# State-space scan: per-head differences on VectorE, wide exponentials on ScalarE, step size as a factor of the tokens on GpSimd

### Which function is being tuned?

```python
a_cs = jnp.cumsum(dt * a_head.reshape(SSD_G, e), axis=2)
seg = a_cs[:, :, :, None] - a_cs[:, :, None, :]
decay = jnp.exp(jnp.where(lower, seg, -jnp.inf))
xdt = x * dt[..., None]
cb = jnp.einsum('bclgn,bcsgn->bclsg', cmat, bmat)
y_diag = jnp.einsum('bclsge,bcsgep->bclgep', cb[..., None] * decay, xdt)
...
chunk_states = jnp.einsum('bclgn,bclge,bclgep->bcgepn', bmat, decay_end, xdt)
...
y_off = jnp.einsum('bclgn,bcgepn,bclge->bclgep', cmat, s_in, jnp.exp(a_cs))
```

### What does the change do?

- The minimum and the subtraction of the own sum become one instruction per head and direction on VectorE: 8 of 128 columns per tile instead of 2 of 512. The own sum is read from SBUF (`dts`), not from PSUM.
- ScalarE takes one exponential of 512 columns per direction, without bias; ln(dt) is gone.
- dt is multiplied into the turned tokens for both directions by GpSimd (`xdt`, 3 instructions of 512 elements per half group), and TensorE reads `xdt` instead of `xtok`. `xdt` lies in the raw slots of `sow0` and `sow1`, so the low parts of these are made before the scan (`sow0` by GpSimd, `sow1` by VectorE), and `sow3` and `sow4` are loaded after it. In the scan GpSimd makes only the low part of `sow2`, in the last four half groups.
- The first rows are fetched when the convolutions are done, not after z. The projections z14 and z15 come behind the first turning of tokens.

```diff
-    add(numbered("xs", XCH) + numbered("z", XCH))
+    add(numbered("xs", XCH) + numbered("z", XCH - 2))
...
-    add(turned(0) + states(0))
+    add(turned(0) + [f"z{XCH - 2}", f"z{XCH - 1}"] + states(0))
...
-SOW_AT = {9: "sow3", 16: "sow4", 23: "sow5"}
+SOW_AT = {23: "sow5"}
...
             sp.wait_ge(acs_out, 16)
-            taken(sp, JOB["z15"])
+            sp.wait_ge(conv_out, 24)
             fetch_rows(0)
...
+            finished(sp, JOB[f"y{2 * SSD_G - 1}_{TILES - 1}"])
+            load(AT["sow3"])
+            load(AT["sow4"])
...
+            def stepped_x(hg, t):
+
+                pool.wait_ge(lo_done, SPLIT_NO["sow1" if hg % 2 else "sow0"] + 1)
+                taken(pool, JOB[f"xt{hg}_1"])
+                if hg >= 2:
+                    finished(pool, JOB[f"y{hg - 2}_{TILES - 1}"])
+                pool.tensor_tensor(
+                    xdt[hg % 2][:, :, t, :].rearrange("p r (h d) -> p r h d", h=4),
+                    xtok[:, hg % 2, t, :].rearrange("p (h d) -> p h d", h=4).unsqueeze(1).to_broadcast([P, 2, 4, 64]),
+                    dt4[:, t, :, 4 * hg:4 * hg + 4].unsqueeze(3).to_broadcast([P, 2, 4, 64]),
+                    ALU.mult).then_inc(xdt_ready, 1)
...
                     weighted_x(hg + 1, 1)
-                for i in range(3 * hg // 2, 3 * (hg + 1) // 2):
-                    low_step(SPLIT_NO["sow0"] + i // LOW_STEPS, i % LOW_STEPS)
+                    for t in range(TILES):
+                        stepped_x(hg + 1, t)
+                if hg == LOW_STEPS:
+                    pool.wait_ge(lo_done, SPLIT_NO["sow2"])
+                if hg >= LOW_STEPS:
+                    low_step(SPLIT_NO["sow2"], hg - LOW_STEPS)
...
-                        act.wait_ge(seg_clamped, 2 * n + dr + 1)
-                        for i in range(4):
-                            h = dr * 32 + 4 * hg + i
-                            part = seg[:, n % SEGS, dr, i * P:(i + 1) * P]
-                            ins = act.activation(part, part, ACT.Exp,
-                                                 bias=bias3[:, t, h:h + 1], scale=1.0)
-                        ins.then_inc(seg_exp, 1)
+                        act.wait_ge(seg_formed, 2 * n + dr + 1)
+                        act.activation(seg[:, n % SEGS, dr, :], seg[:, n % SEGS, dr, :],
+                                       ACT.Exp).then_inc(seg_exp, 1)
...
-            def clamped(n):
+            def differences(n):
...
                 for dr in range(2):
-                    h = dr * 32 + 4 * hg
-                    dve.tensor_tensor(seg[:, n % SEGS, dr, :].rearrange("p (h l) -> p h l", h=4),
-                                      rowb[:, n % ROWS, dr, :].rearrange("p (h l) -> p h l", h=4),
-                                      acs_at[t][:, h:h + 4].unsqueeze(2).to_broadcast([P, 4, P]),
-                                      ALU.min).then_inc(seg_clamped, 1)
+                    for i in range(4):
+                        own = dts[:, 5, 64 * t + 32 * dr + 4 * hg + i:64 * t + 32 * dr + 4 * hg + i + 1]
+                        ins = dve.tensor_scalar(seg[:, n % SEGS, dr, i * P:(i + 1) * P],
+                                                rowb[:, n % ROWS, dr, i * P:(i + 1) * P], own, own,
+                                                ALU.min, ALU.subtract)
+                    ins.then_inc(seg_formed, 1)
...
-                            terms.append((p_, xtok[:, hg % 2, t, i * 64:(i + 1) * 64],
+                            terms.append((p_, xdt[hg % 2][:, dr, t, i * 64:(i + 1) * 64],
```

More of the change, by code:

```diff
@@ L65 @@
 LOW_STEPS = 4
-TINY = 1e-36
 CBM_BANK = 6
@@ L447, in build @@
         pf = mk.put("pf", [512])
-        xw = mk.put("xw", [4, 256])
-        seg = mk.put("seg", [SEGS, 2, 512])
+        rowb = mk.put("rowb", [ROWS, 2, 512])
         dskip = [mk.put("dskip0", [P]), mk.put("dskip1", [P]),
-                 nc.alloc_sbuf_tensor_at("dskip2", [P, P], F32, offset=dts_at)]
+                 nc.alloc_sbuf_tensor_at("dskip2", [P, P], F32, offset=dts_at + 7 * TILES * 64 * 4)]
+        xdt = [raw[:, AT[name] % RAW, 0:2 * TILES * 256].rearrange("p (d t c) -> p d t c", d=2, t=TILES)
+               for name in ("sow0", "sow1")]
         mh = Map(low, free)
-        rowb = mh.put("rowb", [ROWS, 2, 512])
+        seg = mh.put("seg", [SEGS, 2, 512])
+        xw = mh.put("xw", [4, 256])
         xtok = mh.put("xtok", [2, TILES, 256])
@@ L473, in build @@
         cbm = [bank[CBM_BANK + dr][:, 0:NTOK].rearrange("p (t l) -> p t l", t=TILES) for dr in range(2)]
-        acs_at = [bank[CBM_BANK][:, NTOK:NTOK + 64], bank[CBM_BANK][:, NTOK + 64:], bank[CBM_BANK + 1][:, NTOK:NTOK + 64]]
         dec_at = [bank[CBM_BANK + 1][:, NTOK + 64 + 32 * dr:NTOK + 96 + 32 * dr] for dr in range(2)]
@@ L546, in build @@
             sem("pf_out"))
-        seg_clamped, seg_exp, seg_masked, row_exp, ce_ready, dskip_ready, y_ready = (
-            sem("seg_clamped"), sem("seg_exp"), sem("seg_masked"), sem("row_exp"), sem("ce_ready"),
+        seg_formed, seg_exp, seg_masked, row_exp, ce_ready, dskip_ready, y_ready = (
+            sem("seg_formed"), sem("seg_exp"), sem("seg_masked"), sem("row_exp"), sem("ce_ready"),
             sem("dskip_ready"), sem("y_ready"))
@@ L552, in build @@
         stores, log_done = sem("stores"), sem("log_done")
+        xdt_ready = sem("xdt_ready")
         def v(name, i=0, n=None):
@@ L818, in _ @@
             moe(0)
-            low_to("zw7")
+            low_to("sow0")
             taken(pool, JOB[f"comb0_{KC - 1}"])
@@ L837, in weighted_x @@
                             wdt3[:, t, h:h + 4].unsqueeze(2).to_broadcast([P, 4, 64]), ALU.mult).then_inc(xw_ready, 1)
+            dt4 = dts[:, 0, :].rearrange("p (t r h) -> p t r h", t=TILES, r=2)
+            def stepped_x(hg, t):
[8 more added lines that the diff above has]
+                    ALU.mult).then_inc(xdt_ready, 1)
             pool.wait_ge(wdt_ready, 1)
@@ L843, in _ @@
             weighted_x(0, 1)
+            for t in range(TILES):
+                stepped_x(0, t)
             for hg in range(2 * SSD_G):
@@ L1279, in _ @@
             act.dma_start(acs_dram, acsT[0:64, :]).then_inc(acs_out, 16)
-            act.wait_ge(dt_by_dve, 3)
-            act.activation(dts[:, 7, :], dts[:, 7, :], ACT.Ln).then_inc(dt_by_act, 1)
             conv_step(6)
@@ L1288, in _, with gate_out @@
             conv_step(24)
[L1289 to L1296, removed]
+            def gate_out(c):
+                n = JOB[f"z{c}"]
+                finished(act, n)
+                took(act.activation(z[:, c, :], bk(n)[:, 0:NTOK], ACT.Silu), n)
+            for i in range(7):
+                split_to(f"zw{i + 1}" if i < 6 else "sow0")
+                gate_out(2 * i)
+                gate_out(2 * i + 1)
+            split_to("sow1")
             def turned_out(hg):
@@ L1306, in turned_out @@
                     act.wait_ge(xw_ready, 4 * (hg - 1))
-                    finished(act, JOB[f"y{hg - 2}_2"])
+                    act.wait_ge(xdt_ready, TILES * (hg - 1))
                 out_of(f"xt{hg}_0", (xtok[:, hg % 2, 0:2, :],
@@ L1318, in skip_weights, with third_high @@
                                    scale=v("ssd_d", 2 * hg + c, 1)).then_inc(dskip_ready, 1)
-            bias3 = dts[:, 7, :].rearrange("p (t d) -> p t d", t=TILES)
+            def third_high(i):
+                q = SPLIT_NO["sow2"]
+                if i == 0:
+                    act.wait_ge(raw_in[AT["sow2"] % RAW], 16 * (AT["sow2"] // RAW + 1))
+                w = slice(i * PIECE // LOW_STEPS, (i + 1) * PIECE // LOW_STEPS)
+                ins = act.copy(whi[:, q % SPL, w], raw[:, AT["sow2"] % RAW, w])
+                if i == LOW_STEPS - 1:
+                    ins.then_inc(hi_done, 1)
+            skip_weights(0)
+            gate_out(XCH - 2)
+            finished(act, JOB["z15"])
             turned_out(0)
-            skip_weights(0)
-            act.wait_ge(dt_by_dve, 4)
+            gate_out(XCH - 1)
+            exp_and_log()
             for hg in range(2 * SSD_G):
@@ L1327, in _ @@
                     for dr in range(2):
-                        act.wait_ge(seg_clamped, 2 * n + dr + 1)
-                        for i in range(4):
-                            h = dr * 32 + 4 * hg + i
-                            part = seg[:, n % SEGS, dr, i * P:(i + 1) * P]
-                            ins = act.activation(part, part, ACT.Exp,
-                                                 bias=bias3[:, t, h:h + 1], scale=1.0)
-                        ins.then_inc(seg_exp, 1)
+                        act.wait_ge(seg_formed, 2 * n + dr + 1)
+                        act.activation(seg[:, n % SEGS, dr, :], seg[:, n % SEGS, dr, :],
+                                       ACT.Exp).then_inc(seg_exp, 1)
                     if t < TILES - 1:
-                        act.wait_ge(seg_clamped, 2 * (n + 1) + 2)
+                        act.wait_ge(seg_formed, 2 * (n + 1) + 2)
                         for dr in range(2):
@@ L1347, in _ @@
```

(33 more changed lines are left out.)

### What does the profiler show before the change?

The page is one execution under the profiler, slowest core; times in us unless marked ns, Lnnn a source line. Parts: engine busy times, 40 slices in busy tenths (PEclk is TensorE's granted clock), DMA queues, the critical chain, the costliest instruction groups (busy, mean ns, idle before and its releaser), DMA issues.

```text
span 1166.4 us, 16830 instructions
## 1 busy us (share of the span) xinstructions
PE 1056.7 (91%) x5726; PEld 827.6 (71%) x5726; DVE 672.9 (58%) x1123; ACT 643.9 (55%) x1152; POOL 317.9 (27%) x269
## 2 busy tenths in 40 slices
PE   5899998999899999998799999968767989999997
PEld 1685753447766788886599999957656975788885
DVE  1532763434346999995566630077666134798994
ACT  2614433436235878885565543398765324588880
POOL 0520910003102000002436565366655610200000
PEclk9899999999998999999899999988988999899999
DMA  9643527992149999985323333576550303999983
GB/s 385 227 187 144 198 108 306 423 421 101 72 146 354 411 410 411 411 357 216 118 76 109 133 121 109 171 191 187 154 140 10 144 1 136 381 412 409 411 319 126
DMA packets 86366, 266.71 MB, mean 229 GB/s; under 512 B 7328, under 2 KB 39584, under 8 KB 73248
## 3 DMA queue, kind: packets, MB, share of 16 engines
q1 hardware_dynamic: 78496, 243.30, 55.5%
q0 software_dynamic: 2880, 12.58, 2.9%
q10 hardware_dynamic: 4928, 10.01, 2.4%
HBM read 245.68 MB, written 15.47 MB: 224 GB/s over the span
## 4 chain that ended last, share of the span: by engine, by line
PE 68%; DMA 12%; ACT 8%; DVE 6%; issue 3%; POOL 3%; SPq 1%; ACTq 0%; POOLq 0%; DVEq 0%
PE bank L2091 16%; PE bank L2093 16%; PE bank L2092 16%; DMA modw<-wide_mods 4%; PE bank L2115 3%; PE bank L2375 2%; POOL wlo L736 2%; PE bank L2177 2%; ACT seg L1332 2%; DMA h_blk<-h_rows,tok_of 2%; PE bank L2636 2%; DMA rowb<-acs_rows 2%; ACT whi L881 2%; DMA modb<-modb 1%; PE bank L2350 1%
## 5 line engine op out<-in xcount | busy, mean ns | idle before, releaser
L736 POOL TENSOR_TENSOR wlo<-raw,whi 128x512 fp32r<-128x512 f32 x156 | 206.0, 1351 | 264.0 <-ACT whi L881 258.2
L2091 PE MATMUL bank<-hhi,whi 128*128 128x384 f32 (+1 forms) x504 | 175.8, 349 | 13.8 <-DVE hlo L1451 10.3
L2092 PE MATMUL bank<-hlo,whi 128*128 128x384 f32 (+1 forms) x504 | 172.2, 342 | 0.0
L2093 PE MATMUL bank<-hhi,wlo 128*128 128x384 f32 (+1 forms) x504 | 171.9, 341 | 0.0
L1829 DVE TENSOR_TENSOR wlo<-raw_more,whi 128x1024 fp32r<-128x1024 f32 x108 | 129.1, 1221 | 17.0 <-ACT whi L1144 15.3
L1829 DVE TENSOR_TENSOR wlo<-raw,whi 128x1024 fp32r<-128x1024 f32 x108 | 128.0, 1218 | 8.9 <-ACT whi L1144 6.5
L1144 ACT CAST whi<-raw_more 128x1024 fp32r<-128x1024 f32 x108 | 111.5, 1049 | 31.5 <-PE bank L2093 26.4
L1144 ACT CAST whi<-raw 128x1024 fp32r<-128x1024 f32 x108 | 111.3, 1053 | 21.5 <-DMA raw<-experts 10.2
L2091 PE MATMUL bank<-whi,blk_hi 128*128 128x512 f32 x288 | 115.1, 400 | 0.0
L2092 PE MATMUL bank<-wlo,blk_hi 128*128 128x512 f32 x288 | 113.8, 395 | 0.0
L2093 PE MATMUL bank<-whi,blk_lo 128*128 128x512 f32 x288 | 113.8, 395 | 0.0
(11 more groups left out here) (353 smaller groups left out, 1978.4 us busy)
## 6 DMA issues: line engine op xcount, KB each, us to landing
raw<-stream SPq DMA_DIRECT2D x56, 1024.0 KB, 4.8
raw<-experts SPq DMA_DIRECT2D x108, 512.0 KB, 10.6
raw_more<-experts SPq DMA_DIRECT2D x108, 512.0 KB, 10.6
modw<-wide_mods SPq DMA_DIRECT2D x37, 1024.0 KB, 13.3
rowb<-acs_rows SPq DMA_DIRECT2D x48, 256.0 KB, 5.5
shared<-shared SPq DMA_DIRECT2D x6, 1024.0 KB, 5.9
h_next<-h_blk SPq DMA_DIRECT2D x9, 512.0 KB, 9.3
y_rows<-y_sb ACTq DMA_DIRECT2D x9, 512.0 KB, 6.7
```

The lines of the kernel that those rows point to most:

```text
L736: ins = pool.tensor_tensor(wlo[:, q % SPL, w], raw[:, pos % RAW, w], whi[:, q % SPL, w].bitcast(F32), ALU.subtract)
L2091: pe.matmul(dst, whi_, xhi_, start=first, stop=False)
L2092: pe.matmul(dst, whi_, xlo_, start=False, stop=False)
L2093: return pe.matmul(dst, wlo_, xhi_, start=False, stop=last)
```

### What were the times without the change?

| | |
|---|---|
| median of 3 runs | 1171.13 us (1168.4 to 1172.69) |
| profiled execution | 1168.29 us, span 1166.4 us, granted clock 0.969 |
| busy: PE, DVE, ACT, POOL | 1056.7, 672.9, 643.9, 317.9 us |
| last z projection ends, first y tile starts | 755.1 us, 767.9 us |
| last y tile ends | about 872.5 us |

### What happened to the run time?

The kernel now needs 3.0% more time.

The changed kernel took 1204.45 us (median of 4 runs, 1201.9 to 1208.41) against 1169.93 us for the kernel before on the same chip: a ratio of 1.030, 95% interval 1.0267 to 1.0334. The profiled execution has a span of 1206.6 us, 40.2 us above the one before.

What follows compares the result with a forecast made beforehand. The prediction took VectorE, its differences waiting beside GpSimd, to bound the scan at 5.4 to 6.4 us a tile. Some 35 us of loss less 4 at the start gave +31 us: 1200 us, between 1160 and 1222.

Steps and rivals of the forecast that it cites:

- The mechanism: Scan: VectorE's all-SBUF differences wait out GpSimd instructions; one to two waits a tile make the scan 24 to 49 us longer.
- What bounds the scan: Scan: ScalarE sets the pace before, 104.5 us for 24 tiles; afterwards VectorE, at 5.4 to 6.4 us a tile.
- Two wide exponentials: ScalarE in the scan: two of about 0.6 us a tile, instead of 2.35 us of issue.
- the early start: Start of scan: early rows and moved z14 and z15 let the first tile start perhaps 4 us sooner.
- The cost of a difference alone: VectorE in the scan: 0.28 us alone, about 0.25 in a row; eight take 2.0 us a tile instead of 1.3.
- without waiting VectorE would need about 4.4 us a tile: Scan: differences 2.0, masking 1.3, gating 0.4, states and masks 0.65 us a tile; no gain.
- The waiting: VectorE differences beside GpSimd: one or two of eight a tile wait out a GpSimd instruction, 1.3 us each instead of 0.25.
- GpSimd's work: GpSimd in the scan: grows to about 3.9 us a tile, with the stepped tokens (dt times tokens) at 1.28 us.
- VectorE's other work: Scan, beside the differences: masking 1.3, gating 0.4, share of states and masks 0.65; 2.35 us a tile.
- The loss in the scan: Scan: some 35 us, taken between 24 more (one wait a tile) and 49 more (two).
- The late loads: Loads of sow3 and sow4 fall where the DMA queues are idle and cost nothing.
- the short differences would slip in between GpSimd's instructions: Rival, scan: VectorE needs 4.2 us a tile, 1160 us with the early start; faster by over 0.5% got 0.18.

Runs made afterwards that it cites:

- the five variants: Changed kernel with wide differences, own sum from PSUM 1174.64 us, from SBUF 1206.86; GpSimd multiplications cut 1177.85; no stepped tokens 1184.06; PSUM minimum without subtraction 1154.02.

### Why was the prediction right?

The forecast was 1200 us, slower; measured were 1204.45, against 1169.93 before. The mechanism was the forecast one; that the number came so close owes something to luck, told below.

**The main cause.** The eight short differences have all their operands in SBUF, and beside a GpSimd instruction they wait. VectorE's time for them rose from 27.0 to 82.4 us in the stretch of the scan, of which 35 us are waiting and 20 us the longer work, and the stretch grew from 104.6 to 144.2 us. It is shown from both sides. With each difference as a minimum and a subtraction whose second operand lies in PSUM, the kernel took 1174.6 us; with the same two instructions and the operand in SBUF it took 1206.9. With the narrow differences kept and GpSimd's multiplications cut to 4 elements from the third half group on, it took 1177.9. For the narrow instruction itself it was not tried which of its operands must leave SBUF; the pair with one operand moved was run with the wide form.

**What bounds the scan: right after the change, too simple before it.** The prediction saw ScalarE as the one that sets the pace before, with 181 narrow exponentials and no idle time, and VectorE after. In the changed kernel VectorE is busy 92% of the scan and ScalarE waits 31.1 us for the differences; the chain of work that ended last goes through the differences for 34.1% of the scan. Before, ScalarE was busy 83.4 of 104.6 us, and the chain shows three parts of about one size: the narrow exponentials (21.5%), TensorE's multiplications with `seg` (19.6%) and the fetch of the rows (18.0%). Two wide exponentials take 1.15 us together, as forecast (1.2).

**The cost of a difference alone: right.** Forecast at 2.0 us for eight, measured at 2.14 us beside an idle GpSimd, instead of 1.28 us for the two wide minima. The forecast also said that without waiting VectorE would need about 4.4 us a tile, no gain. With GpSimd's multiplications cut to 4 elements VectorE was busy 105.8 / 24 = 4.4 us a tile, and the scan ran at 117.8 / 24 = 4.9, since it did not keep VectorE busy all the time. So there is no room for the moved work even without waiting: with PSUM operands (2.5 us a tile for the differences) the kernel was still 0.5% slower than before the change, and only with the subtraction left out altogether did it come to 1154.0 us, 1.1% faster. The loss has two layers. About 30 us are waiting (1204.5 - 1174.6). Under it some 20 us are work that moved from ScalarE's bias to VectorE: 1174.6 - 1154.0 = 20.6 us, or 18 us when each is compared with the kernel before on its own chip. These 20 us eat up the gain of 12 to 14 us from ScalarE's relief and the early start.

**The waiting: right in kind, coarse in size.** It was read from two instructions of the projection stage that took 1.34 and 1.44 us beside GpSimd; the second took 0.42 us right after, without. That each waits out one GpSimd instruction is what the changed kernel shows: a difference starts as each of GpSimd's seven ends. The forecast lay between one and two such waits in every tile, 3.05 to 4.1 us for eight differences. Over the six groups from 787 to 822 us the trace has (2.92 + 5.67 + 2.30 + 3.12 + 5.65 + 2.14) / 6 = 3.6 us. But the waits aren't spread evenly, and there are more and shorter ones: one group in three stands wholly beside seven or eight GpSimd instructions, waits seven or eight times and takes 5.7 or 6.6 us, the others take 2.1 to 3.1 us. A wait there costs 3.5 / 7 = 0.5 us, not 1.05. GpSimd's work was forecast at 3.9 us a tile and was 81.4 / 24 = 3.4, since a stepped multiplication took 1.04 us and not 1.28.

The Trainium skill, SBUF — State Buffer, section "Who interferes with whom", describes this: VectorE and GpSimd share a pair of SBUF ports as an exclusive lock, which a VectorE instruction takes in a two-port mode (which `tensor_scalar` can enter) or when it has two SBUF inputs. The trace agrees on which operands matter: 0.68 us for a wide minimum with a PSUM operand, 1.12 us with an SBUF one, and 0.68 us for masking from PSUM beside any load. The same section says that either engine can be the one that blocks, whichever issues first. Here GpSimd was held up by the wide instructions with two SBUF inputs (957 ns instead of 616 for a weighting), but not by the narrow `tensor_scalar` ones: its row multiplications took 1273 ns beside them and 1278 before the change. The order of issue alone does not tell this difference of the two forms.

**Where luck helped.** The forecast of 5.4 to 6.4 us a tile holds the measured 144.2 / 24 = 6.0 us, but two of its terms were off in opposite ways. Beside the differences (82.4 / 24 = 3.4 us) VectorE's other work took 50.1 / 24 = 2.1 us a tile, not 2.35, and 11.7 / 24 = 0.5 us a tile in which VectorE stood idle was put at nothing. The loss in the scan was set at 35 us, between 24 and 49, for no reason given; the profiled execution has 39.6. Less the 4 us of the early start that made 31 us in all, and the medians have 34.5.

**The early start: right in direction, somewhat smaller.** Forecast was a first tile 4 us sooner. From the first convolution to the first y tile the trace has 768.4 - 595.9 = 172.5 us, against 767.9 - 592.5 = 175.4 before: 2.9 us sooner, and 2.4 to 4.5 us sooner in the five variants. By the clock of the profiled execution the tile starts 0.5 us later, because the 3.4 us of delay were there already. From the last z projection to the first y tile it is 768.4 - 759.4 = 9.0 us against 767.9 - 755.0 = 12.9, but 1.65 us of that are TensorE's first turnings, which now stand ahead of the last z pair.

**The late loads: right.** `sow3` and `sow4` are loaded after the scan, and the time from the last gating to the end is 294.0 us against 293.9.

**Rivals.** That the short differences would slip in between GpSimd's instructions, with 1160 us, did not come true. That eight small instructions are dear in themselves, with no waiting that matters, is refuted by the pair of runs with four wide ones: they differ by 32 us through the place of one operand alone. TensorE's clock is no cause: its granted clock over the scan fell from 0.92 to 0.74, but VectorE waited only 5.4 us for y tiles in it, and with two wide instructions and the operand in SBUF the scan took 144.9 us, just as long, at a granted clock of 0.84.

The profiled sum closes: 3.4 us later at the first convolution, 2.9 us less from there to the first y tile, 39.6 us in the scan and 0.1 behind it make 40.2 us. The 3.4 us are no part of the change as far as the runs show, and the profiled execution was the slowest of the four (1208.41 us); between the medians it is 34.5 us.

### What carries over to other kernels?

Before work is moved to VectorE, look where its operands lie and what GpSimd does at that time: a second operand in PSUM kept 0.68 us instructions at 0.68 us, and the same operand in SBUF cost this kernel 32 us. Look in the trace of the kernel before for instructions of that kind beside a busy and beside an idle GpSimd; the two durations (here 1.44 against 0.42 us) price the move better than either alone. Then count GpSimd's instructions beside the moved work, since each of them made one short difference wait. And where the bias of an activation does a subtraction for nothing, making the activation wide is paid for on the engine that takes the subtraction over, here with about 20 us.

### What was not expected of the hardware?

- Who waits depends on the form. Beside narrow `tensor_scalar` differences, 128 columns each, GpSimd's instructions kept their length (1273 ns against 1278) and VectorE did all the waiting. Beside 512-column `tensor_tensor` with two SBUF inputs both waited (GpSimd's busy time in the scan rose from 81.4 us with the PSUM operand to 101.0 us).
- TensorE's granted clock over the scan was 0.74 with the differences waiting, 0.92 before the change and 0.90 with the PSUM operand. In the changed kernel eight multiplications with `seg` took 0.61 us in some y tiles and 1.12 us in others:

```profile
800.06 1.12 PE L2669 MATMUL bank<-seg,raw 128*64 128x128 f32 x8 [5.03 <-issue]
...
806.29 0.61 PE L2669 MATMUL bank<-seg,raw 128*64 128x128 f32 x8
```

  The granted clock was 0.50 from 800 to 804 us and 1.00 from 806 to 808 us. In the timeline from 780 to 824 us those of 1.12 us come behind idle time of TensorE of 2.9 to 5.0 us, so this scan, waiting on VectorE, ran TensorE partly at the lower of its two levels. It cost little here, since VectorE was the one waited for.
